# Hybrid decoder block on one core: where HGRN slabs are read, when compression runs, and what TensorE does first

**Trace summary.** The page is one execution under the profiler, slowest core; times in us unless marked ns, Lnnn a source line. Parts: engine busy times, 40 slices in busy tenths (PEclk is TensorE's granted clock), DMA queues, the critical chain, the costliest instruction groups (busy, mean ns, idle before and its releaser), DMA issues.

```text
span 489.4 us, 9629 instructions
## 1 busy us (share of the span) xinstructions
PE 474.8 (97%) x3938; PEld 462.8 (95%) x3938; DVE 359.8 (74%) x647; ACT 255.9 (52%) x379; POOL 157.4 (32%) x157
## 2 busy tenths in 40 slices
PE   3999999999999999999999999999999999999995
PEld 3999999999899999999999999999999999999995
DVE  4897999899978775989696755888674357655653
ACT  6966635363484555844366444566554245433541
POOL 1072800702800006992067334546645220000000
PEclk9999999999999999999999999999999999999999
DMA  9965553325525485355537235234435535767502
GB/s 298 322 193 176 173 173 93 98 86 173 173 88 172 137 209 173 97 173 174 171 107 239 87 90 168 88 102 158 130 129 173 174 95 192 232 218 255 173 1 86
DMA packets 77030, 76.43 MB, mean 156 GB/s; under 512 B 6783, under 2 KB 75775, under 8 KB 76987
## 3 DMA queue, kind: packets, MB, share of 16 engines
q1 hardware_dynamic: 76699, 75.64, 49.5%
q10 hardware_dynamic: 288, 0.18, 0.2%
HBM read 74.77 MB, written 1.05 MB: 155 GB/s over the span
## 4 chain that ended last, share of the span: by engine, by line
PE 88%; DVE 9%; DMA 1%; issue 1%; ACT 0%; DVEq 0%
PE ps L970 71%; PE ps L1142 3%; DVE WL L603 3%; PE ps L995 2%; PE ps L1094 2%; PE ps L1083 1%; PE ps L1158 1%; DVE R L648 1%; DVE CP L813 1%; DVE R L649 1%; PE ps L1110 1%; DMA R<-x 1%; DVE PM L716 1%; PE ps L1097 1%; PE ps L1112 1%
## 5 line engine op out<-in xcount | busy, mean ns | idle before, releaser
L970 PE MATMUL ps<-hH,WL 128*128 128x256 f32 x696 | 200.6, 288 | 1.0 <-DVE WL L603 1.0
L970 PE MATMUL ps<-hL,WH 128*128 128x256 f32 x696 | 197.7, 284 | 0.0
L970 PE MATMUL ps<-hH,WH 128*128 128x256 f32 x696 | 197.7, 284 | 0.0
L603 DVE TENSOR_TENSOR WL<-W,WH 128x2048 fp32r<-128x2048 f32 x66 | 152.2, 2307 | 16.1 <-PE ps L970 15.7
L420 ACT ACTIVATE WH<-W 128x2048 fp32r<-128x2048 f32 x66 | 124.6, 1889 | 58.4 <-PE ps L970 58.3
L970 PEld LDWEIGHTS ps<-hH,WL 128*128 128x128 f32 x696 | 132.8, 191 | 2.2 <-DVE WL L603 1.2
L970 PEld LDWEIGHTS ps<-hL,WH 128*128 128x128 f32 x696 | 132.8, 191 | 0.8 <-issue 0.7
L970 PEld LDWEIGHTS ps<-hH,WH 128*128 128x128 f32 x696 | 132.8, 191 | 0.0
L381 POOL TENSOR_SCALAR R<-R,st 128x256 f32<-128x256 f32 x32 | 29.2, 923 | 80.1 <-DVE st L782 80.1
L970 PE MATMUL ps<-bH,WL 128*128 128x256 f32 x192 | 54.9, 286 | 0.0
L970 PE MATMUL ps<-bL,WH 128*128 128x256 f32 x192 | 54.3, 283 | 0.0
(11 more groups left out here) (191 smaller groups left out, 756.0 us busy)
## 6 DMA issues: line engine op xcount, KB each, us to landing
W<-w_in SPq DMA_DIRECT2D x49, 1024.0 KB, 5.2
W<-w_branch SPq DMA_DIRECT2D x12, 1024.0 KB, 5.0
W<-w_out SPq DMA_DIRECT2D x4, 1024.0 KB, 5.4
R<-x SPq DMA_DIRECT2D x2, 512.0 KB, 4.6
W<-w_in SPq DMA_DIRECT2D x2, 512.0 KB, 6.7
R<-cmp_w SPq DMA_DIRECT2D x2, 512.0 KB, 8.4
OC<-pool_w SPq DMA_DIRECT2D x4, 256.0 KB, 5.8
R<-x SPq DMA_DIRECT2D x1, 1024.0 KB, 7.2
```

Of the source, the lines that this page charges most:

```text
L603: dve.tensor_tensor(WL[:, s % 2, :, 0:n], W[:, s % 3, :, 0:n], WH[:, s % 3, :, 0:n], ALU.subtract).then_inc(s_lo, 1)
L970: mm = pe.matmul(o, l, r, start=(k == 0 and j == 0 and not (split and c)), stop=(k == KC - 1 and j == 2 and not (split and not c)))
```

**Starting point.**

| what | value |
| --- | --- |
| time, median of 3 runs | 491.25 us (491.23 to 491.64) |
| the profiled execution: its own time | 491.25 us |
| its span in the trace | 489.4 us |
| TensorE matmuls busy | 474.8 us (97%) |
| VectorE busy | 359.8 us (74%) |
| ScalarE busy | 255.9 us (52%) |
| GpSimd busy | 157.4 us (32%) |
| 60 to 95 us: VectorE, ScalarE busy | 31.6 us, 12.9 us of 35 |
| 95 to 130 us: VectorE, ScalarE busy | 33.9 us, 16.3 us of 35 |
| 130 to 165 us: VectorE, ScalarE busy | 29.4 us, 21.1 us of 35 |
| one read of a 128x512 slab by VectorE as a copy (L795) | 0.69 us |
| one copy of a head's output (L636) | 0.42 us |
| one compression read (L813, 8 operations) | 8 x 0.41 us |
| one slab's product in the chain of waits, most of them (48 matmuls) | 5.75 us |
| granted TensorE clock | 1.00 |

**Computes.**

```python
h = rms_norm(x, pre_norm)
z = h @ w_in                     # 1024 x 12848, split into the parts below
(a_q, a_kc, a_vc, a_ks, a_vs, a_kw, a_vw, a_gate, a_silu,
 b_v, b_silu, c_q, c_f, c_i, c_silu, merge_logits) = split(z)
ck = einsum('bcpgd,pde->bcge', kc[:, cidx] + pe_k, w_ck)   # 15 windows of 32 tokens
cv = einsum('bcpgd,pde->bcge', vc[:, cidx] + pe_v, w_cv)
...                              # compressed, selected and windowed attention -> o_a
...                              # pooling mixer -> o_b
f = lb + (1 - lb) * sigmoid(c_f); k = 1 - f                # HGRN2, 8 heads of 128
A = cumsum(log f)
o_c = decayed causal attention of c_q on k, times c_i
o_c = rms_norm(o_c, hgrn_norm) * silu(c_silu)
y = einsum('btnc,ncd->btnd', stack(o_a, o_b * silu, o_c), w_branch)
merged = sum_n sigmoid(merge_logits) * y
x = x + rms_norm(merged @ w_out, post_norm)
```

**Patch.** The HGRN queries and values and two attention values are read out of PSUM by ScalarE instead of VectorE, and so is each head's output, which ScalarE squares straight from PSUM. The compression slabs (kc, vc) come four places later in the order, and keys and values are compressed in one visit of TensorE, the keys into partitions 64 to 127. A memset of zeros comes first on VectorE, and TensorE multiplies these zeros 18 times before the transposes. The first product takes its three kinds of matmul interleaved instead of in three passes.

```diff
@@ -52,8 +52,8 @@
     out = [("f", n, "in", C_HF + n * SLAB) for n in range(4)]
     for n in range(4):
         out += [("hq", n, "in", C_HQ + n * SLAB), ("hv", n, "in", C_HI + n * SLAB)]
-    out += [("kc", 0, "in", C_KC), ("vc", 0, "in", C_VC), ("vs", 0, "in", C_VS), ("vw", 0, "in", C_VW),
-            ("gate", 0, "in", C_GATE), ("q", 2, "in", C_Q + 2 * SLAB)]
+    out += [("vs", 0, "in", C_VS), ("vw", 0, "in", C_VW), ("gate", 0, "in", C_GATE), ("q", 2, "in", C_Q + 2 * SLAB),
+            ("kc", 0, "in", C_KC), ("vc", 0, "in", C_VC)]
     out += [("bv", n, "in", C_BV + n * SLAB) for n in range(4)]
...
@@ -71,8 +71,8 @@
 LAST = NS - 5
 WHERE = {(s[0], s[1]) + tuple(s[4:]): i for i, s in enumerate(SLABS)}
 TOKEN_MAJOR = ("hv", "vs", "vw", "out")
-BY_ACT = ("f", "gate", "bv", "q", "ks", "kw", "silu", "merge", "out")
-BY_DVE = ("hq", "hv", "kc", "vc", "ks", "kw", "vs", "vw", "q", "silu", "branch", "out")
+BY_ACT = ("f", "hq", "hv", "vs", "vw", "gate", "bv", "q", "ks", "kw", "silu", "merge", "out")
+BY_DVE = ("kc", "vc", "ks", "kw", "q", "silu", "branch", "out")
 ACT_READS = [sum(x[0] in BY_ACT for x in SLABS[:i + 1]) for i in range(NS)]
...
+WARM = 18
 
...
 
-        ck_out = ps[0:64, 5, 0:GROUPS * NCMP].rearrange("p (g c) -> p g c", g=GROUPS)
+        ck_out = ps[64:128, 5, 0:GROUPS * NCMP].rearrange("p (g c) -> p g c", g=GROUPS)
 
         def query_halves(s):
...
                 for h in range(HG):
                     if s == U0 + 2 + 2 * h:
-                        act.wait_ge(s_hoc, h + 1)
-                        act.activation(SQ[:, h % 2], OC[:, h, :], ACT.Square).then_inc(s_hsq, 1)
+                        act.wait_ge(s_hpv, 2 * h + 2)
+                        act.wait_ge(s_scan, h // 2 + 1)
+                        act.activation(SQ[:, h % 2], ps[:, 6, 0:T], ACT.Square).then_inc(s_hsq, 1)
+                        act.activation(OC[:, h, :], ps[:, 6, 0:T], ACT.Copy).then_inc(s_hoc, 1)
                 for p in range(HG // 2):
                     if s == U0 + 5 + 4 * p:
...
                 if s == CK:
-                    act.wait_ge(s_cpe, 1)
+                    act.wait_ge(s_cpe, 2)
                     for half in range(2):
                         last = act.activation(CKS[64 * half:64 * half + 64, 0, :, 0:NCMP], ck_out, ACT.Copy)
...
                     return
                 act.wait_ge(s_prod, s + 1)
-                if kind == "f":
+                b2 = bank(s).rearrange("p (c t) -> p c t", c=2)
+                if kind == "hq":
+                    act.activation(HQ[:, 2 * n:2 * n + 2, :], b2, ACT.Copy).then_inc(s_read_a, 1)
+                elif kind == "hv":
+                    act.activation(HV[:, :, SLAB * n:SLAB * n + SLAB], b2, ACT.Copy).then_inc(s_read_a, 1)
+                elif kind in ("vs", "vw"):
+                    act.activation(VV[:, 0 if kind == "vs" else 1], b2, ACT.Copy).then_inc(s_read_a, 1)
+                elif kind == "f":
                     act.activation(OC[:, 2 * n:2 * n + 2, :].rearrange("p c t -> p (c t)"), bank(s),
                                    ACT.Sigmoid).then_inc(s_read_a, 1)
...
                     forget(s - 1)
                 for h in range(HG):
-                    if s == U0 + 2 + 2 * h:
-                        dve.wait_ge(s_hpv, 2 * h + 2)
-                        dve.tensor_copy(OC[:, h, :], ps[:, 6, 0:T]).then_inc(s_hoc, 1)
                     if s == U0 + 5 + 4 * (h // 2):
                         dve.wait_ge(s_hrs, h // 2 + 1)
+                        dve.wait_ge(s_hoc, h + 1)
                         dve.scalar_tensor_tensor(out=OC[:, h, :], in0=OC[:, h, :], scalar=st_hn[:, h:h + 1], in1=RS[:, h % 2],
                                                  op0=ALU.mult, op1=ALU.mult).then_inc(s_hn, 1)
                 for h in range(HG):
                     if s == U0 - 2 + 2 * h:
                         dve.wait_ge(s_hexp, h // 2 + 1)
+                        dve.wait_ge(s_read_a, ACT_READS[WHERE[("hq", h // 2)]])
                         for i, b in enumerate(LEVELS):
                             ev = QK[h // 2 % 2][:, i, h % 2].rearrange("p (n w) -> p n w", w=2 * b)
...
                     for half in range(2):
                         last = dve.tensor_tensor(CKS[64 * half:64 * half + 64, 1, :, 0:NCMP], ck_out,
-                                                 CKS[0:64, 0, :, 0:NCMP], ALU.subtract)
+                                                 CKS[64:128, 0, :, 0:NCMP], ALU.subtract)
                     last.then_inc(s_ck, 1)
                 if s == CV:
...
                 b2 = b.rearrange("p (c t) -> p c t", c=2)
-                if kind == "hq":
-                    last = dve.tensor_copy(HQ[:, 2 * n:2 * n + 2, :], b2)
-                elif kind == "q":
+                if kind == "q":
                     for src, own, other in query_halves(s):
                         last = dve.tensor_tensor(other, src, own, ALU.subtract)
-                elif kind == "hv":
-                    last = dve.tensor_copy(HV[:, :, SLAB * n:SLAB * n + SLAB], b2)
                 elif kind in ("kc", "vc"):
 
 
@@ -816,8 +822,6 @@
                     for (src, own, other), (_, hi_own, _) in zip(key_halves(s, 1), key_halves(s, 0)):
                         dve.tensor_tensor(own, src, hi_own, ALU.subtract)
                         last = dve.tensor_tensor(other, src, hi_own, ALU.subtract)
-                elif kind in ("vs", "vw"):
-                    last = dve.tensor_copy(VV[:, 0 if kind == "vs" else 1], b2)
                 elif kind == "silu":
                     br = SLABS[s][4]
...
 
+            dve.memset(PM[:, :, 0:P], 0.0).then_inc(s_zero, 1)
             dve.memset(st_eps, EPS).then_inc(s_init, 1)
-            dve.memset(PM[:, :, 0:P], 0.0)
             dve.memset(CKS[:, :, :, NCMP:16].bitcast(F32), 0.0)
 
...
                 h, i = u // 2, u % 2
                 pe.wait_ge(s_hmask, u + 1)
-                pe.wait_ge(s_read_v, DVE_READS[WHERE[("hv", h // 2)]])
+                pe.wait_ge(s_read_a, ACT_READS[WHERE[("hv", h // 2)]])
                 if h and i == 0:
                     pe.wait_ge(s_hoc, h)
...
                 mm.then_inc(s_hpv, 1)
 
-            def compress(a):
+            def compress():
                 pe.wait_ge(s_cw, 32)
                 pe.wait_ge(s_read_v, DVE_READS[WHERE[("vc", 0)]])
-                if a:
-                    pe.wait_ge(s_hoc, HG)
+                pe.wait_ge(s_hoc, HG)
                 for j in range(CB // 2):
-                    rows = cpe[:, a, j].rearrange("p g c -> p (g c)")
-                    if a:
-                        mm = pe.matmul(ps[0:GROUPS * NCMP, 6, 0:HEAD], rows, WC[:, a, j, :],
-                                       start=(j == 0), stop=(j == CB // 2 - 1))
-                    else:
-                        mm = pe.matmul(ps[0:HEAD, 5, 0:GROUPS * NCMP], WC[:, a, j, :], rows,
-                                       start=(j == 0), stop=(j == CB // 2 - 1))
-                mm.then_inc(s_cpe, 1)
+                    keys, values = (cpe[:, a, j].rearrange("p g c -> p (g c)") for a in range(2))
+                    end = dict(start=(j == 0), stop=(j == CB // 2 - 1))
+                    mk = pe.matmul(ck_out.rearrange("p g c -> p (g c)"), WC[:, 0, j, :], keys, **end)
+                    mv = pe.matmul(ps[0:GROUPS * NCMP, 6, 0:HEAD], values, WC[:, 1, j, :], **end)
+                mk.then_inc(s_cpe, 1)
+                mv.then_inc(s_cpe, 1)
 
             def mix(s):
                 if 0 <= s - U0 < NU:
@@ -1046,9 +1047,7 @@
                         mm = pe.transpose(ps[:, 4, GATES * i:GATES * i + GATES], GL[0:GATES, P * i:P * i + P],
                                           ident[0:GATES, 0:GATES])
                     mm.then_inc(s_gt, 1)
-                    compress(0)
-                if s == CV:
-                    compress(1)
+                    compress()
                 if s == CX:
                     pe.wait_ge(s_cv, 1)
...
                 pe.wait_ge(s_apv2, 2 * pair + 2)
                 if pair == 0:
+                    pe.wait_ge(s_read_a, ACT_READS[WHERE[("vw", 0)]])
                     pe.wait_ge(s_pct, 1)
                     pe.wait_ge(s_pct_a, 1)
...
 
             def first_product():
 
-                steps = [(WH, hH, k) for k in range(KC)] + [(WH, hL, k) for k in range(KC)] \
-                    + [(WL, hH, k) for k in range(KC)]
+                steps = [(WH, hH, 0)]
+                for k in range(1, KC):
+                    steps += [(WH, hH, k)] + [(WL, hH, k - 1)] * (k <= FIRST_A) + [(WH, hL, k - 1)]
+                steps += [(WH, hL, KC - 1)] + [(WL, hH, k) for k in range(FIRST_A, KC)]
                 for j, (w, h, k) in enumerate(steps):
-                    if j < KC:
+                    if w is WH and h is hH:
                         pe.wait_ge(s_hx, TT + k + 1)
                         pe.wait_ge(s_hi0a if k < FIRST_A else s_hi0b, 1)
-                    elif j < 2 * KC:
+                    elif w is WH:
```

(4 more changed lines are left out.)

**Forecast.** TensorE, busy 97% of the span, was taken to bound the kernel. Gains of 1.9 (waits), 0.2 (seam) and 0.3 us (start), less 0.2 of new waits, made 2.2 us: 489.0 us, between 487.3 and 490.6.

**Effect.** Run time went up by 1.0%.

| what | before | after |
| --- | --- | --- |
| time, median | 491.24 us (491.23 to 491.64, 4 runs) | 496.23 us (496.01 to 496.84, 4 runs) |
| the profiled execution's span | 489.4 us | 495.0 us |
| ratio after to before, 95% interval | | 1.0101 (1.0087 to 1.0115) |
| TensorE matmuls, VectorE, ScalarE busy | 474.8, 359.8, 255.9 us | 481.8, 355.8, 262.4 us |
| granted TensorE clock, mean | 0.999 | 0.988 |

The kernel became slower by 5.0 us. Two lines of the page after, in 40 slices of 12.4 us, show where: matmul busy in tenths, and the granted clock in tenths of full speed.

What follows compares the result with a forecast made beforehand.

Steps and rivals of the forecast that it cites:

- The compression reads land where VectorE was busy 29.4 of 35 us; 0.2 us of new waits may appear.: Compression reads, 3.2 us each, moved four slabs later: possible new TensorE waits, counted as a 0.2 us loss.
- The strongest way to slower: Slabs 16 to 19: compression reads plus 5 us multiplications per head delay VectorE; TensorE waits 3.5 us, 492.3 us; slower: 0.05.
- The copies taken from VectorE remove the 1.9 us of waits and no more.: Between 60 and 130 us: moving copies off VectorE ends TensorE's three waits for WL residuals, gaining 1.9 us.
- In one visit the 64 compression matmuls stay serial, and a seam of 0.19 us goes.: Compression: matmuls, 62 ns each, stay serial when merged; one of two seams goes, counted as 0.2 us gain.
- The start gains 0.3 us, since WL for the second product bounds it.: Start: zeros halve the transposes' 3.27 us, but WL comes only at 16.8 instead of 17.07 us: 0.3 us gain.

**Why the prediction was wrong.**

The prediction was a gain of 2.2 us, to 489.0 us, and the kernel took 496.23, a loss of 5.0 us. The main cause is the new order of slabs: it puts the gate slab, with half the matmuls, at place 14, and TensorE reaches the mixing of slab 16 at 113.1 instead of 117.9 us. There it releases GpSimd's last group of subtractions (114.97 us) just as VectorE begins to multiply the fifth head (115.08 us). Each multiplication then follows the last at 0.63 instead of 0.20 us, TensorE waits 2.8 us for the head and 1.2 and 1.0 us behind it, and its granted clock falls to half for about 10 us, in which one product takes 8.46 instead of 6.02 us. With the old order put back and all else kept the kernel took 487.54 us; with the new order alone in the kernel before, 498.57 us; with the new order and GpSimd held until the head was done, 490.69 us. So the order costs 8.7 us (9.0 when each time is set against the kernel before as it ran beside it), of which 5.5 are the overlap with what follows from it: 2.4 us of waits (5.1 against 2.7 with GpSimd held), 2.4 us of the longer product, and the rest in the small matmuls at the low clock.

Point by point:

- **"The compression reads land where VectorE was busy 29.4 of 35 us; 0.2 us of new waits may appear."** This is the step that failed: the move of the slabs was put at 0.2 us and cost 8.7. It priced the move by VectorE's spare time and looked only at the reads. That the gate slab moved too, that it is short, and that TensorE's arrival at a slab also starts GpSimd, was left out. TensorE's waits from 95 us to the end of the mixing were 5.1 us instead of 1.4, and the low clock came on top. What an overlap of the two engines costs could be read from the kernel before, where most of the first head's multiplications follow at 0.62 to 0.74 us beside GpSimd's second group, and the last ones, without it, at 0.20 us. Even without the overlap 3.2 us stayed. The likely cause is that the reads, moved behind ScalarE's Ln and Exp, no longer fill the 3.0 us that VectorE waits for these; that is read from the traces and not shown by a run of its own.
- **The strongest way to slower** named VectorE's lateness at slabs 16 to 19 but from its own work, 5 us of multiplications per head beside the compression reads, with 3.5 us of waits and 492.3 us. With only the gate slab moved away and the compression reads still late, the kernel took 489.81 us, so that load was not the main cause. The 5 us fit a head that ran in part beside GpSimd (129.47 to 134.65 us in the kernel before); the fifth head, alone, took 3.2 us (117.30 to 120.48), and 8.9 in the changed kernel (115.08 to 123.99). The rival had the place right and the mechanism wrong, and no term for the clock.
- **The copies taken from VectorE remove the 1.9 us of waits and no more.** For the waits this held: in the old order, with the copies on ScalarE, TensorE's waits between 60 and 130 us went. The gain was a little more: slab 10's product starts 1.2 us earlier than before, of which 0.5 is from the start of the kernel and 0.5 the first wait. The product behind a wait takes 6.02 instead of 5.75 us, so each wait costs 0.27 us more than its row. ScalarE had the room that was forecast.
- **In one visit the 64 compression matmuls stay serial, and a seam of 0.19 us goes.** Wrong. Keys and values alternate and go to different halves of the PSUM partitions, and the 64 matmuls took 2.00 instead of 3.93 us. The kernel before with this alone took 490.46 us, 0.8 to 1.1 us less than before, as 1.0 us came back as a wait for WL; 0.2 was forecast. No run separates the alternation from the two halves. The Trainium skill ("TensorE: Matmul & The Clock Gate", section "What picks the tile position") says that the output's start partition sets the column tile. The Trainium skill (the same page, section "The mechanism" of its Part 3) says that the tiles of the array can hold different weights and their matmuls overlap. The 2.00 us agree with that.
- **The start gains 0.3 us, since WL for the second product bounds it.** The mechanism was right: the transposes fell from 3.27 to 2.19 us (a wait of 0.3 us among them), and WL still ended last. The size was 0.46 us (with the old order 488.00 without the zeros, 487.54 with them). The second product began at 16.67 instead of 17.17 us. The term was small because VectorE's row before WL was taken as fixed: its subtraction for WL began at 14.33 instead of 14.78 us, of which 0.28 was a wait for ScalarE's WH that went.

The gains were thus worth 3.7 to 4.0 us together instead of 2.4, and the order turned them into a loss.

**What to carry to other kernels.**

When slabs of unequal length change places, redraw the arrival times: what a fast engine reaches earlier it also releases earlier, and the work it releases (here GpSimd's) can fall on the one operation that the critical engine is waiting for. Before pricing a move by an engine's spare share, list who else starts at that point and whether the two use the same access to memory. A long wait of TensorE can cost more than itself: here a product 2.4 us longer stood behind a wait of 2.8 us, while waits of up to 1.4 us left the clock alone.

**What the runs showed of the hardware.**

- VectorE operations with two SBUF inputs and GpSimd operations on SBUF ran in turn: 0.63 us for each pair, against 0.20 us for VectorE's alone. It did not always go against VectorE: with the gate slab at place 17 GpSimd's first two operations began inside the head's multiplications (117.94 us) and took 3.17 us, against 1.18 to 1.38 us for the groups that began at 50, 87 or 115 to 118 us in these runs, while VectorE kept 0.20 us. In this one case VectorE's row of multiplications was already running and GpSimd was held up; where GpSimd's group was running first, VectorE was.
- A longer VectorE operation held GpSimd up too: GpSimd operations that take 0.61 us took 2.66 to 2.71 us where VectorE's subtraction for WL (2.28 us) ran beside them (89.84 us in the kernel before).
- In the changed kernel TensorE waited 2.8 us (until 124.05 us); its granted clock was still 1.00 until 124.5 us, 0.50 (the 1.2 GHz level) from 125.0 to 135.0, and 1.00 again from 135.5 us on. With the new order alone it waited 2.5 and 1.8 us, and the clock was 0.50 from 128 to 134 us. Waits of up to 1.4 us, and five of them, left the clock at 1.00 in the run with GpSimd held back.
- 128x128 transposes took 204 ns each at the start and 0.11 us later, while the records show a granted clock of 1.00 for both; after 6.3 us of multiplied zeros they started about 0.11 us apart at the start as well, but for one wait of 0.3 us.
- Two streams of matmuls with 60 and 64 columns of weights, in different halves of the output partitions, started 31 ns apart on average; one stream alone started 62 ns apart. No run alternates them within one half.
